# A fused transformer kernel: scores in two PSUM banks, channel blocks in one, activation work moved to odd rounds, one gate moved ahead

## The edit

Scores use the bank SCORES in even rounds and the former spare bank (`acc[:, 1, 512:]`) in odd ones. All channel blocks of the rounds use CHANNEL. The two compressed value products of round 0 move to two other parts of `acc`. Within a round of ScalarE the copy of the channel block comes ahead of the tables and turns, and the high part of the convolution behind them; the GELU of the S5 branch moves from round 4k + 4 to round 4k + 7, and its low part on VectorE from rounds 5, 9 and 13 to round 8, round 12 and behind round 15. An 18th gate block is computed behind the output transposes instead of among the late ones.

```diff
--- before.py
+++ after.py
@@ -60,11 +60,11 @@
 
 D_Q, D_KVC, D_NG, D_U, D_KV, D_U3, D_MIXED = 0, 4, 8, 9, 12, 16, 17
 W1_CHUNK = [D_MIXED + c for c in (0, 1, 3, 4, 6, 7, 9, 10)]
-EARLY = [(i, b) for i in range(KD) for b in range(3)][:17]
+EARLY = [(i, b) for i in range(KD) for b in range(3)][:18]
 D_ROUNDS = D_MIXED + 16
 D_CONV = [D_ROUNDS + c for c in (0, 1, 2, 4, 5, 6, 7, 9, 10, 11, 12, 14)]
 D_B = [D_ROUNDS + c for c in (3, 8, 13, 18)]
-E_CHUNK = [D_MIXED + c for c in (2, 5, 8, 11, 12, 13, 14, 15)] + [D_ROUNDS + c for c in (15, 16, 17, 19, 20, 21, 22, 23, 24)]
+E_CHUNK = [D_MIXED + c for c in (2, 5, 8, 11, 12, 13, 14, 15)] + [D_ROUNDS + c for c in (15, 16, 17, 19, 20, 21, 22, 23, 24, 25)]
 
 SPLIT_AFTER = {0: [6], 1: [7], 2: [8], 3: [9, 10], 4: [11], 5: [12], 6: [13], 7: [14, 15], 8: [16], 9: [17],
                10: [18], 11: [19, 20], 12: [21], 13: [22], 14: [23], 15: [24, 25]}
@@ -73,8 +73,8 @@
 LATE = {}
 for _i in range(KD):
     for _name in [f"g{_i}{_b}" for _b in range(3) if (_i, _b) not in EARLY] + [f"lin{_i}", f"br{_i}"]:
-        LATE[_name] = D_ROUNDS + 25 + len(LATE)
-D_PAD = D_ROUNDS + 25 + len(LATE)
+        LATE[_name] = D_ROUNDS + 26 + len(LATE)
+D_PAD = D_ROUNDS + 26 + len(LATE)
 D_OUT = D_PAD + 1
 TWO_PI_EXACT = 6.283185307179586
 TWO_PI = 6.283185
@@ -175,16 +175,16 @@
     _channel = [f"cv{_r}"] if _r < 12 else [f"e{_r - 4}"]
     _cmp = [["pct"], ["co0", "co1"]] if _r == 0 else [[], []]
     BANKED2 += _new + _cmp[0] + _turn + _channel + _cmp[1]
-    BANK2.update(zip(_new + (_cmp[0] + _turn), [SCORES, INPUTS, TURNED]))
-    BANK2.update(zip(_channel + _cmp[1], [SPARE if _r % 2 else CHANNEL, SPARE, TURNED]))
+    BANK2.update(zip(_new + (_cmp[0] + _turn), [SPARE if _r % 2 else SCORES, INPUTS, TURNED]))
+    BANK2.update(zip(_channel + _cmp[1], [CHANNEL, SPARE + 3, SPARE + 2]))
     BY_ACT2 += _turn + _new[:1] + _cmp[0] + (_channel if _r >= 12 or _r % 3 == 0 else []) + _cmp[1]
     BY_DVE2 += ([f"bu{_r + 1}"] if _r + 1 < ROUNDS else []) + (_channel if _r < 12 and _r % 3 else [])
     JOBS2 += (_new if _r % 4 != 3 else _new[:1]) + _cmp[0] + _turn + _cmp[1] + ([f"pv{_r - 1}"] if _r else []) + ([f"y5{_r - 1}"] if _r and _r % 2 == 0 else [])
 _ots = [f"ot{b}" for b in range(4)]
 _tail = ["pt15", "e12", "e13", "e14", "e15", "e16"]
-BANKED2 += _tail + _ots
-BANK2.update(zip(_tail + _ots, [TURNED, CHANNEL, SPARE, SCORES, INPUTS, CHANNEL, TURNED, SCORES, INPUTS, CHANNEL]))
-BY_ACT2 += _tail
+BANKED2 += _tail + _ots + ["e17"]
+BANK2.update(zip(_tail + _ots + ["e17"], [TURNED, CHANNEL, SPARE, SCORES, INPUTS, CHANNEL, TURNED, SCORES, INPUTS, CHANNEL, SPARE]))
+BY_ACT2 += _tail + ["e17"]
 BY_DVE2 += _ots
 JOBS2 += ["pt15", "pv15", "y515"] + _ots
 _late = []
@@ -324,7 +324,7 @@
 
         ohi, olo = sb("ohi", [P, 4, S], F32R), sb("olo", [P, 4, S], F32R)
         gx = sb("gx", [P, 4, S])
-        gates32 += [gx[:, j, :] for j in range(3)] + [xn[:, t, 512:768] for t in range(T)]
+        gates32 += [gx[:, j, :] for j in range(3)] + [xn[:, t, 512:768] for t in range(T)] + [xn[:, 0, 768:D]]
         mxhi, mxlo = sb("mxhi", [P, KD, S], F32R), sb("mxlo", [P, KD, S], F32R)
         gsg, sgl = sb("gsg", [P, 2, 3, S]), sb("sgl", [P, 2, S])
         mt = sb("mt", [P, 3, S])
@@ -1336,7 +1336,8 @@
 
 
         def bank2(name, cols=slice(0, 512)):
-            return W[BANK2[name]][:, cols] if BANK2[name] < SPARE else acc[:, 1, 512:D][:, cols]
+            b = BANK2[name]
+            return (W[b] if b < SPARE else [acc[:, 1, 512:D], acc[:, 0, 0:512], acc[:, 0, 512:D], acc[:, 1, 0:512]][b - SPARE])[:, cols]
 
         def begin2(pe, name):
 
@@ -1579,6 +1580,7 @@
                 for t in range(T):
                     m = nc.tensor.transpose(bank2(f"ot{b}", slice(t * P, (t + 1) * P)), otok[:, t, b * P:(b + 1) * P], ident[:, :])
                 done(f"ot{b}", m)
+            early(17)
             for i in range(KD):
                 for b in range(3):
                     if (i, b) not in EARLY:
@@ -1774,16 +1776,9 @@
                     ins = nc.scalar.activation(sm[:, t, b, 0:nkeys(t)], bank2(f"sc{r}", slice(b * S, b * S + nkeys(t))), ACT.Exp,
                                                bias=nm[:, t, b:b + 1], accum_out=rs[:, r // 4 % 2, h % 2, t, b:b + 1])
                 emptied(f"sc{r}", ins)
-                if 3 <= r <= 12 and r % 3 == 0:
-                    vec2.wait(act, BY_DVE2.index(f"cv{r - 1}") + 1)
-                    cv_hi.inc(nc.scalar.activation(cvhi[:, r // 3 - 1, :], cvt[:, :], ACT.Copy))
                 if r == 0:
                     job2.wait(act, JOB2["pct"])
                     copy("pct", pcT[:, :, :].rearrange("p t n -> p (t n)"), bank2("pct", slice(0, S)))
-                if t == 0 and h + 1 < 8:
-                    tables(h + 1)
-                if t == 1 and h + 2 < 8:
-                    turns(h + 2)
                 if r >= 12:
                     early(r - 4)
                 elif r % 3 == 0:
@@ -1791,12 +1786,19 @@
                     if r:
                         cz.wait(act, r // 3)
                     copy(f"cv{r}", cc[:, :], bank2(f"cv{r}", slice(0, S)))
+                if t == 0 and h + 1 < 8:
+                    tables(h + 1)
+                if t == 1 and h + 2 < 8:
+                    turns(h + 2)
                 if r == 0:
                     for i in range(T):
                         job2.wait(act, JOB2[f"co{i}"])
                         copy(f"co{i}", otok[:, i, :], bank2(f"co{i}"))
+                if 3 <= r <= 12 and r % 3 == 0:
+                    vec2.wait(act, BY_DVE2.index(f"cv{r - 1}") + 1)
+                    cv_hi.inc(nc.scalar.activation(cvhi[:, r // 3 - 1, :], cvt[:, :], ACT.Copy))
                 split_hi(act, place, SPLIT_AFTER[r])
-                if r >= 4 and r % 4 == 0:
+                if r >= 7 and r % 4 == 3:
                     s5_gelu(r // 4 - 1)
             turned_back(15)
             early(12, 13)
@@ -2017,6 +2020,8 @@
             def s5_sum(k):
 
                 job2.wait(dve, JOB2[f"y5{4 * k + 3}"])
+                if k:
+                    y5_split.wait(dve, k)
                 y5sum.inc(stt(out=y5t[:, :], in0=uT[:, k, :], scalar=par[:, PN["ssm_d"]][:, k:k + 1], in1=acc[:, 1, k % 2 * S:(k % 2 + 1) * S], op0=ALU.mult, op1=ALU.add))
 
             def s5_low(k):
@@ -2075,6 +2080,8 @@
                     combine(r // 4 - 1)
                 if r + 1 < ROUNDS:
                     front(r + 1)
+                if r % 4 == 0 and r > 4:
+                    s5_low(r // 4 - 2)
                 if r % 4 == 0 and r:
                     s5_sum(r // 4 - 1)
                 if r % 2 == 1 and r < 12:
@@ -2097,8 +2104,7 @@
                 if 3 <= r <= 12 and r % 3 == 0:
                     cv_hi.wait(dve, r // 3)
                     cv_split.inc(tt(cvlo[:, r // 3 - 1, :], cvt[:, :], cvhi[:, r // 3 - 1, :].bitcast(F32), ALU.subtract))
-                if r % 4 == 1 and r > 1:
-                    s5_low(r // 4 - 1)
+            s5_low(2)
             combine(3)
             split_lo(dve, place, [E_CHUNK[12] + 6])
             s5_sum(3)
@@ -2109,6 +2115,7 @@
                 o_hi.wait(dve, b + 1)
                 ins = tt(olo[:, b, :], bank2(f"ot{b}", slice(0, S)), ohi[:, b, :].bitcast(F32), ALU.subtract)
                 emptied(f"ot{b}", ins)
+            split_lo(dve, place, [E_CHUNK[17] + 6])
 
             def mixed_low(i):
                 mix_hi.wait(dve, i + 1)
@@ -2437,7 +2444,7 @@
     parts = list(region(q)) + twice + list(region(ng)) + [u[0], u[1], u[2]] + list(region(np.concatenate([ks, kw, vs, vw], axis=1))) + [u[3]]
     chunks.update(zip(W1_CHUNK, [c for i in range(2) for c in region(a["cmp_w1_2"][0, i])]))
     chunks.update(zip(E_CHUNK, [mg[b * KD + i] for i, b in EARLY]))
-    parts += [chunks[c] for c in range(D_MIXED, D_ROUNDS + 25)]
+    parts += [chunks[c] for c in range(D_MIXED, D_ROUNDS + 26)]
 
     def half(v, i):
         return v[:, i * P:(i + 1) * P].reshape(4, P, P).transpose(1, 0, 2).reshape(P, -1)
```

## The program it belongs to

```python
def s5_mixer(u, ...):       # 32 groups of 64 complex states; scan over time
    bu = einsum('bsgh,gph->bsgp', u, b_bar)
    states = associative_scan(combine, (a, bu), axis=1)
    y = einsum('bsgp,ghp->bsgh', states, c).real + d_skip * u
    y = gelu(y)
    y_lin, y_gate = split(y @ w_glu, 2)
    return y_lin * sigmoid(y_gate)

def short_conv_mixer(xin, gate_b, gate_c, conv_w, w_out):
    z = conv_general_dilated(gate_c * xin, conv_w, ...)   # 3 taps, per channel
    return (gate_b * z) @ w_out

# attention: 8 heads of 64; compressed, selected and window branches
s_sel = einsum(qc, kg) * scale;  p_sel = masked_softmax(s_sel);  o_sel = einsum(p_sel, vg)
s_win = einsum(qc, kwc) * scale; p_win = masked_softmax(s_win);  o_win = einsum(p_win, vwc)

gates = sigmoid(mix_gates).reshape(b, s, 3, 1024)
mixed = gates[:, :, 0] * y_ssm + gates[:, :, 1] * y_conv + gates[:, :, 2] * y_attn
x = x + mixed @ w_out
```

## Where the time went without the edit

| what | value |
|---|---|
| median of 3 runs | 1497.79 us (1497.61 to 1499.7) |
| profiled execution, own time | 1497.05 us |
| span | 1495.2 us |
| busy: PE, DVE, ACT, POOL | 1467.2, 1144.2, 770.8, 142.5 us |
| granted TensorE clock, mean | 0.99 |

### One profiled run, no edit

How to read it: one execution, slowest core, us unless ns; L and a number is a source line. 1 busy time by engine, 2 the same in 40 slices (tenths; PEclk the granted TensorE clock), 3 DMA queues, 4 the chain that set the end, 5 groups by cost and what they waited for, 6 DMA issues and landing times.

```text
span 1495.2 us, 24499 instructions
## 1 busy us (share of the span) xinstructions
PE 1467.2 (98%) x8583; PEld 1274.8 (85%) x8583; DVE 1144.2 (77%) x1833; ACT 770.8 (52%) x1258; POOL 142.5 (10%) x140
## 2 busy tenths in 40 slices
PE   8999999999999999999999999999999999999999
PEld 7888889888888888889878888898877789888887
DVE  5787777877778777787787777778699867567776
ACT  6334376564344543447655443577678655453432
POOL 0000024100000000004120000112323300000000
PEclk9999999999999999999999999999999999999999
DMA  8666555446665666655456665557322256546652
GB/s 315 197 195 196 184 169 169 155 155 197 197 185 193 214 198 196 186 194 171 126 169 200 201 196 184 162 190 232 94 73 84 85 147 189 186 156 194 197 190 82
DMA packets 71361, 261.75 MB, mean 175 GB/s; under 512 B 8048, under 2 KB 8048, under 8 KB 71024
## 3 DMA queue, kind: packets, MB, share of 16 engines
q1 hardware_dynamic: 69984, 253.79, 53.6%
q10 hardware_dynamic: 1296, 6.85, 1.3%
HBM read 259.56 MB, written 1.05 MB: 174 GB/s over the span
## 4 chain that ended last, share of the span: by engine, by line
PE 89%; DVE 5%; ACT 3%; issue 1%; POOL 1%; DMA 0%; ACTq 0%; DVEq 0%
PE work L757 25%; PE work L758 12%; PE acc L472 8%; PE acc L470 8%; PE acc L471 8%; PE work L470 8%; PE work L471 7%; PE work L472 7%; DVE wlo L456 1%; PE work L1482 1%; ACT whi L449 1%; PE acc L1511 1%; PE work L1483 0%; PE acc L1547 0%; DVE frac L1892 0%
## 5 line engine op out<-in xcount | busy, mean ns | idle before, releaser
L456 DVE TENSOR_TENSOR wlo<-raw,whi 128x1024 fp32r<-128x1024 f32 x460 | 549.6, 1221 | 189.6 <-ACT whi L449 188.2
L757 PE MATMUL work<-xboth,whi 128*128 128x512 f32 x1600 | 560.7, 394 | 0.0
L449 ACT ACTIVATE whi<-raw 128x1024 fp32r<-128x1024 f32 x480 | 475.9, 1040 | 53.1 <-PE work L472 35.8
L758 PE MATMUL work<-xboth,wlo 128*128 128x256 f32 x1600 | 444.3, 278 | 0.0
L757 PEld LDWEIGHTS work<-xboth,whi 128*128 128x128 f32 x1600 | 299.8, 187 | 69.2
L758 PEld LDWEIGHTS work<-xboth,wlo 128*128 128x128 f32 x1600 | 300.8, 188 | 4.3
L835 ACT ACTIVATE sg<-sg 128x256 f32<-128x256 f32 x100 | 41.8, 418 | 476.0 <-DVE sg L876 476.0
L472 PE MATMUL acc<-whi,hlo 128*128 128x512 f32 x440 | 173.7, 395 | 0.0
L471 PE MATMUL acc<-wlo,hhi 128*128 128x512 f32 x440 | 173.5, 394 | 0.0
L470 PE MATMUL acc<-whi,hhi 128*128 128x512 f32 x440 | 173.3, 394 | 0.0
L470 PE MATMUL work<-xboth,whi 128*128 128x256 f32 x488 | 142.9, 293 | 0.0
(11 more groups left out here) (437 smaller groups left out, 2095.2 us busy)
## 6 DMA issues: line engine op xcount, KB each, us to landing
raw<-stream SPq DMA_DIRECT2D x480, 512.0 KB, 3.7
par<-pm ACTq DMA_DIRECT2D x2, 1644.5 KB, 7.3
pfa<-pf_a ACTq DMA_DIRECT2D x3, 516.0 KB, 4.6
pfb<-pf_b ACTq DMA_DIRECT2D x2, 516.0 KB, 8.3
x<-x_in SPq DMA_DIRECT2D x2, 512.0 KB, 6.1
out<-x SPq DMA_DIRECT2D x4, 256.0 KB, 2.0
par<-pm ACTq DMA_DIRECT2D x1, 820.0 KB, 4.2
pre<-pf_a ACTq DMA_DIRECT2D x1, 4.0 KB, 4.4
```

What stands on the lines that cost most here:

```text
L449: nc.scalar.activation(chunk(whi, place, c)[:, cols], chunk(raw, place, c)[:, cols], ACT.Copy).then_inc(hi_ready, 1)
L456: nc.vector.tensor_tensor(chunk(wlo, place, c)[:, cols], chunk(raw, place, c)[:, cols], chunk(whi, place, c)[:, cols].bitcast(F32), ALU.su ...
L757: nc.tensor.matmul(o[:, :], hi[:, k * P:(k + 1) * P], xboth[:, k, :], start=k == 0, stop=False)
L758: m = nc.tensor.matmul(o[:, 0:S], lo[:, k * P:(k + 1) * P], xhi[:, k, :], start=False, stop=k == KD - 1)
```

## A guess before measuring

The prediction took the rounds as tight on VectorE, with TensorE and VectorE alternating at the shared channel bank: +16 - 3 - 3.2, about +10 us over 1497.8, so 1508 us, range 1494 to 1519.

## Measured

Run time went up by 1.8%.

| | before | after |
|---|---|---|
| median | 1498.2 us | 1524.99 us |
| span of the profiled execution | 1495.2 us | 1523.4 us |
| granted clock, mean | 0.99 | 0.98 |

The kernel became slower by 1.75% (ratio 1.0175, 95% interval 1.0162 to 1.0188), 26.8 us, more than 2.5 times the 10 us that were forecast and outside the range.

A forecast was written before the change was run, and what follows sets the result against it.

The forecast's parts named there:

- the 10 us that were forecast: Whole kernel: +16 - 3 - 3.2, about +10 us over 1497.8; slower by over 0.2% was given 0.76.
- blocks would wait for VectorE, in eight rounds, up to 3.95 us each: Channel blocks in eight of the first twelve rounds: each starts up to 3.95 us later, 31.6 us in all.
- the four without the fraction on VectorE: Even rounds, where VectorE does no fraction: said to lose less than the up to 3.95 us of round 6.
- half of the eight times 3.95 us would be absorbed: Rounds: part of 31.6 us falls into existing waits and slow clock, so half, 16 us, was taken as added.
- tight on VectorE: The 16 rounds: VectorE busy 109.49 of 120 us, TensorE 112.31, at a granted clock of 0.93.
- TensorE's clock needs no term of its own: Rounds: the sum had no term for clock; slow clock appeared only as something that part of the 31.6 us falls into.
- two score banks save 3 of the 5.0 us of waits for exponentials: TensorE's scores in the rounds: no wait for the previous exponential, partly reappearing at the transposes; 3 of 5.0 us saved.
- the gate in the tail saves 3.2 us: Behind the rounds: the 18th gate fills the gap before the first linear product, saving 3.2 us.
- moving the activation does nothing: Moved activation work: it changes an engine with slack, so nothing was counted.

## Afterwards

### Why the prediction was right in direction and wrong in size

**The cause of the result.** The change puts all channel blocks (24 matmuls in each round, for the convolution or a gate) in one PSUM bank, a buffer for results of TensorE. TensorE can then start the block of round r + 1 only when VectorE has read that of round r, and in eight rounds VectorE reads it behind the state inputs of round r + 1, which TensorE makes just ahead of the waiting block. So the two engines alternate. With only the bank assignments put into the kernel before, it took 1524.05 us, against 1524.99 for the whole change; with only them put back in the changed kernel, it took 1492.43 us against 1497.97 before. With VectorE reading the block ahead of the state inputs, and the banks as in the change, it took 1496.43 us.

**That blocks would wait for VectorE, in eight rounds, up to 3.95 us each: right.** There were eight waits, from 1.69 to 3.93 us, and as forecast the four without the fraction on VectorE were shorter in sum, 10.1 us against 14.4. In round 6, the round that the forecast took as its example, the wait was 3.93 us.

**That half of the eight times 3.95 us would be absorbed: wrong.** The forecast allowed 16 us of 31.6. The eight waits sum to 24.5 us. The half rested on no row. Cost in the sum: 8.5 us too little. The rows spoke against it: TensorE idled only 7.7 us in the 122.2 us of the rounds, so there was little for new waits to fall into. The forecast called the rounds tight on VectorE, but in its own row TensorE was busy longer, 112.31 of 120 us against 109.49. And VectorE did not stay busy: after the change VectorE itself waited 36.9 us for scores, against 8.3 before, because its next input stands behind the late block.

**That TensorE's clock needs no term of its own: wrong, and the largest miss.** The forecast put nothing for it. Six of the eight blocks behind waits ran wholly or nearly wholly at the lower of the two levels, 1.2 GHz (their 24 matmuls took 5.1 to 5.3 us), two for the greater part (4.5 us), where 2.97 us are taken at 2.4 GHz. Before the change some blocks were slow too, so the difference counts: in the rounds TensorE was busy 126.27 us instead of 114.51 for the same matmuls, 11.8 us. The forecast read the mean clock of 0.93 in this stretch and even set slow clock down as something that would absorb waits. The Trainium skill, in "TensorE: Matmul & The Clock Gate", section "What's actually happening", says that the throttled state is the default and activity releases it; by that rule, new gaps for TensorE in the rounds meant more slow matmuls behind them, and the trace agrees. The direct test was to give TensorE 24 useless matmuls in each gap: the granted clock in the rounds rose from 0.84 to 1.00 and the time fell from 1525 to 1510.85 us, although 192 matmuls were added. The rounds then still took 17.8 us longer than with the banks put back. That is the alternation at full clock, and up to 2.4 us of it, by an estimate, the useless matmuls, which are longer than three of the gaps.

**That two score banks save 3 of the 5.0 us of waits for exponentials: too low.** All of that wait went, and the 2.7 us for turned probabilities went from the rounds as well: 7.7 us, 4.7 more than counted. Not all of it is the banks' doing: with the old banks and the moved activation work, 4.2 and 0.8 us of these two waits stand in the rounds, so 0.8 and 1.9 us can go without a second score bank. None of the runs had this gain without a price: with VectorE's read moved ahead, 11.6 us of waits for VectorE stay, and the kernel is still 4.0 us slower than with the old banks.

**That the gate in the tail saves 3.2 us: right.** The wait for the low parts of the outputs fell from 3.2 to 0.3 us, and with that gate alone moved the kernel took 1494.81 against 1498.32 us, 3.5 us less.

**That moving the activation does nothing: not so in the trace, and not settled in the time.** With the old banks it takes 2.7 us of waits for ScalarE out of the rounds, but other waits come, and TensorE idles 7.9 us there against 7.7. It also adds a wait of 1.3 us behind the rounds, which stands in all four kernels that have the moved activation work and in none of the three without it. With all of the change but the banks the kernel took 1492.43 us, with the gate alone 1494.81; these 2.4 us of gain lie within overlapping intervals, on two chips.

The sum with the measured terms is 24.5 of waits, minus 7.7 of waits removed, plus 11.8 of slower matmuls, minus 2.8 behind the rounds (306.1 us before, 303.3 after), 25.8 us against 26.8 between the medians. The profiled spans differ by 28.2 us; the other 2.4 us lie ahead of the rounds, where the program is the same; that stretch took 1066.9 us in the profiled execution of the kernel before, and 1069.0 to 1069.6 us in those of the six others.

### What to carry to other kernels

When a double buffer is made single, write down the loop that it closes: who frees the buffer, what that engine does first, and whether that again comes from the engine that waits. If so, price the whole chain, not the part that sticks out of the busy share. A busy share of 91% on the other engine was no cushion here, since that engine began to wait too. Price each new gap of TensorE twice, as the gap and as the slower matmuls behind it, and before giving up a second bank for a small wait elsewhere, try reading the shared one earlier.

### What the runs showed of the hardware

A gap was charged again behind its end. In the changed kernel, behind a wait of 3.93 us, the matmuls of 256 columns started 0.213 us apart (22 intervals in 4.69 us). With 24 useless matmuls put into each gap it was 0.120 us (22 in 2.63 us). The Trainium skill, in "TensorE: Matmul & The Clock Gate", section "Wait — 56ns, not 53.3ns?", gives the columns divided by 1.2 GHz for the slow level, an estimate of 0.2133 us here, and the trace agrees. By its rule for the fast level, columns divided by 2.4 GHz plus 2.5 ns, the estimate is 0.109 us; the matmuls of the rounds measured 0.120 us, and 0.113 us behind the rounds (19 intervals in 2.15 us, with the banks put back).

The gap's length alone did not decide the rate behind it. A wait of 2.20 us behind 3 us of useless matmuls left the next block at full rate, 2.97 us. A wait of 2.08 us without them was followed by a block of 4.46 us. But a wait of 1.89 us without them, in the kernel where VectorE reads the block early, left a block of 2.97 us too. And behind the shortest wait of the changed kernel, 1.69 us, the block began at full rate, fell to half rate after its first three matmuls and came back to full rate for its last six, 4.47 us in all.
